# Attention of the x rows: the output of a chunk pair is turned in the middle of the next chunk, and each head's bias table is reloaded behind its own last softmax

**Profiler page.** The page is one execution under the profiler, slowest core; times in us unless marked ns, Lnnn a source line. Parts: engine busy times, 40 slices in busy tenths (PEclk is TensorE's granted clock), DMA queues, the critical chain, the costliest instruction groups (busy, mean ns, idle before and its releaser), DMA issues.

```text
span 3152.2 us, 59947 instructions
## 1 busy us (share of the span) xinstructions
PE 3033.7 (96%) x24403; PEld 2868.0 (91%) x24403; DVE 2058.5 (65%) x2800; ACT 1209.5 (38%) x1606; POOL 115.4 (4%) x210
## 2 busy tenths in 40 slices
PE   6899998998999999999998999999999999999998
PEld 2499998977999899998997999999999999999998
DVE  5832343456666666666338988888888886545556
ACT  4732222223333333334227555454554443222223
POOL 1000001020000000000000000000000001000000
PEclk8899999999999999999999999999999999999999
DMA  8854323234555555556342444444444446333331
GB/s 307 282 163 121 106 78 101 72 123 124 171 160 166 169 160 165 172 157 204 88 112 83 109 109 120 123 123 118 110 110 123 123 122 210 107 121 119 106 112 55
DMA packets 530664, 425.60 MB, mean 135 GB/s; under 512 B 16374, under 2 KB 463034, under 8 KB 529620
## 3 DMA queue, kind: packets, MB, share of 16 engines
q1 hardware_dynamic: 515634, 368.48, 40.4%
q0 software_dynamic: 14848, 54.50, 5.0%
HBM read 395.44 MB, written 32.02 MB: 136 GB/s over the span
## 4 chain that ended last, share of the span: by engine, by line
PE 92%; DVE 4%; ACT 2%; issue 2%; DMA 1%; DVEq 0%; SPq 0%; ACTq 0%
PE X L1809 8%; PE X L1810 7%; PE X L1811 7%; PE Y L1809 6%; PE Y L1810 5%; PE Y L1811 5%; PE Y L2225 4%; PE Y L2227 4%; PE Y L2226 4%; PE X L2225 3%; PE X L2226 3%; PE X L2227 3%; PE BA L1859 2%; PE BA L1845 2%; PE BT L2246 1%
## 5 line engine op out<-in xcount | busy, mean ns | idle before, releaser
L1065 DVE TENSOR_TENSOR wlo<-raw,whi 128x1024 fp32r<-128x1024 f32 x268 | 325.0, 1223 | 478.7 <-ACT whi L673 474.6
L1809 PE MATMUL X<-hH,whi 128*128 128x260 f32 x1824 | 529.5, 290 | 9.4 <-DVE hL L1786 5.5
L1811 PE MATMUL X<-hH,wlo 128*128 128x260 f32 x1824 | 519.9, 285 | 2.4 <-issue 2.4
L1810 PE MATMUL X<-hL,whi 128*128 128x260 f32 x1824 | 520.6, 285 | 0.0
L673 ACT CAST whi<-raw 128x1024 fp32r<-128x1024 f32 x268 | 278.3, 1049 | 534.4 <-PE X L1811 307.8
L1809 PEld LDWEIGHTS X<-hH,whi 128*128 128x128 f32 x1824 | 348.6, 191 | 37.7 <-issue 26.1
L1809 PE MATMUL Y<-hH,whi 128*128 128x260 f32 x1312 | 377.5, 288 | 0.0
L1810 PE MATMUL Y<-hL,whi 128*128 128x260 f32 x1312 | 371.6, 283 | 0.0
L1811 PE MATMUL Y<-hH,wlo 128*128 128x260 f32 x1312 | 370.7, 283 | 0.0
L1811 PEld LDWEIGHTS X<-hH,wlo 128*128 128x128 f32 x1824 | 349.0, 191 | 2.7 <-issue 2.7
L1810 PEld LDWEIGHTS X<-hL,whi 128*128 128x128 f32 x1824 | 348.2, 191 | 0.0
(11 more groups left out here) (552 smaller groups left out, 8347.1 us busy)
## 6 DMA issues: line engine op xcount, KB each, us to landing
raw<-in_w_in SPq DMA_DIRECT2D x164, 512.0 KB, 3.9
raw<-in_w_ada SPq DMA_DIRECT2D x160, 512.0 KB, 3.8
up_raw<-in_w_up SPq DMA_DIRECT2D x88, 512.0 KB, 6.6
raw<-in_w_up SPq DMA_DIRECT2D x88, 512.0 KB, 6.6
up_raw<-in_w_down SPq DMA_DIRECT2D x44, 512.0 KB, 3.6
raw<-in_w_down SPq DMA_DIRECT2D x44, 512.0 KB, 3.5
raw_ada<-in_w_ada SPq DMA_DIRECT2D x32, 512.0 KB, 5.4
raw<-in_w_o SPq DMA_DIRECT2D x32, 512.0 KB, 4.2
```

What stands on the lines that cost most here:

```text
L1065: dve.tensor_tensor(wlo[u.spl], slots[u.slot], whi[u.spl], ALU.subtract).then_inc(w_lo, 1)
L1809: pe.matmul(ps, h, xh, start=first, stop=False)
L1810: pe.matmul(ps, h, xl, start=False, stop=False)
L1811: return pe.matmul(ps, l, xh, start=False, stop=last)
```

**Starting point.**

- the profiled execution's own time: 3153.85 us
- its span: 3152.2 us
- TensorE matmul busy: 3033.7 us (96%)
- VectorE busy: 2058.5 us (65%)
- ScalarE busy: 1209.5 us (38%)
- TensorE's share of the chain that ended last: 92%

**Reference program.**

```python
q, k, v, p, gb, gc, hc, gl = jnp.split(h @ w_in, SPLITS, axis=-1)
...
# dilated_band_attention, for each of three head groups (dilation 1, 4, 16)
s_ = jnp.where(valid, einsum(q, k) * ATTN_SCALE + bias, NEG_INF)
m = jnp.max(s_, axis=-1, keepdims=True)
p = jnp.exp(s_ - m)
l = jnp.sum(p, axis=-1, keepdims=True)
o = einsum(p / l, v)
...
# the three groups weighted by their softmax denominators, which is one softmax over all their keys
combine_groups(outs, lses).reshape(nb, t, ATTN_OUT) @ w_attn_br
```

**Change tried.**

`turn_outputs` of an even chunk moves on TensorE from behind the query-key products of that chunk to behind its `turn_probs`, which is in the middle of the chunk. On VectorE the copy of the turned outputs to `aT` moves from the end of an odd chunk to the next even chunk, behind both weight splits of that chunk; the one of the last query block stays at the end of the pass. TensorE's wait for that copy (`oT_out`), ahead of the product of probabilities and values, is not touched. The bias tables get a semaphore for each head. GpSimd reloads the table of head 0 after the maximum of chunk 6 and that of head 1 after the maximum of chunk 7, and its requests for the sample keys of b = 4 now stand ahead of both reloads.

```diff
--- before.py
+++ after.py
@@ -343,7 +343,8 @@
 
     u_in, u_used, q2_in, s_mm, s_soft, s_exp, p_tr, p_out, o_mm, o_out, oT_tr, oT_out = named(
         "u_in", "u_used", "q2_in", "s_mm", "s_soft", "s_exp", "p_tr", "p_out", "o_mm", "o_out", "oT_tr", "oT_out")
-    c_cp, ks_used = named("c_cp", "ks_used")
+    c_cp, ks_used, u_in1 = named("c_cp", "ks_used", "u_in1")
+    u_in = (u_in, u_in1)
     qB_in, ks_in, vs_in = ([sem(f"{n}{i}") for i in range(2)] for n in ("qB_in", "ks_in", "vs_in"))
 
     bS_in, ss_tr, ss_max, ss_exp, ss_norm, pts_tr, pts_out, vs_mm, vs_out, nv_out, oTs_mm, oTs_out = named(
@@ -538,14 +539,14 @@
                 rows = caches[g][0].rearrange("b (i d) v h e -> b i d v (h e)", d=DIL[g])[b, :, 0, kv, :]
                 gp.dma_start(dst[:, g * 256:(g + 1) * 256], rows).then_inc(done, 16)
 
-        def bias_tables(pair):
-
-            for h in range(2):
+        def bias_tables(pair, heads):
+
+            for h in heads:
                 for g0, n, w, c in ((0, 1, 256, 0), (1, 2, 512, 256)):
 
                     rows = bass.AP(d_table.tensor, (2 * pair + h) * P * G * RW + g0 * RW + P - 1 + 512 - w,
                                    [[G * RW - 1, P], [RW, n], [1, w]])
-                    gp.dma_start(u_bias[:, h, c:c + n * w].rearrange("p (g n) -> p g n", n=w), rows).then_inc(u_in, 16)
+                    gp.dma_start(u_bias[:, h, c:c + n * w].rearrange("p (g n) -> p g n", n=w), rows).then_inc(u_in[h], 16)
 
         def sample_keys(b):
 
@@ -554,7 +555,7 @@
 
         gp.wait_ge(table_st, 16 * HG)
         gp.wait_ge(xT_st, 16)
-        bias_tables(0)
+        bias_tables(0, (0, 1))
         gp.wait_ge(q_st, 16)
         sample_keys(0)
         sample_keys(1)
@@ -569,13 +570,14 @@
             gp.dma_start(out[name[:-1] + "s"][0, :, 0, 1, :, :].rearrange("b h d -> b (h d)"),
                          ns[:, 2 * AW + g * 256:2 * AW + g * 256 + 256]).then_inc(v_st, 16)
         for b in range(2, NS):
-            if b == 4:
-                gp.wait_ge(u_used, 2)
-                bias_tables(1)
+            if b == 5:
+                for h in range(2):
+                    gp.wait_ge(u_used, 2 + h)
+                    bias_tables(1, (h,))
             gp.wait_ge(ks_used, b + 1)
             sample_keys(b)
 
-        gp.wait_ge(u_used, 3)
+        gp.wait_ge(u_used, 5)
         gp.wait_ge(oT_out, 8)
         gp.dma_start(bS, d_bias[:, :, RW:BW].rearrange("h g n -> (h g) n").unsqueeze(0).to_broadcast([NS, HG * G, NK + 1])
                      ).then_inc(bS_in, 16)
@@ -1194,14 +1196,21 @@
                 src = qk[64 * h:64 * h + 64, 0:QCH, qb * P:(qb + 1) * P].rearrange("p (g j) q -> p j g q", j=2)
                 dve.tensor_copy(q2[64 * h:64 * h + 64, h, :, :], src[:, bass.ds(it, 1)].rearrange("p j g q -> p (j g) q")).then_inc(q2_in, 1)
 
+            def turned_outputs(qb):
+
+                dve.wait_ge(oT_tr, it * 4 + (qb + 2))
+                dst = aT[:, bass.ds(it, 1), qb * P:(qb + 1) * P].rearrange("p k t -> p (k t)")
+                dve.tensor_copy(dst, BO[:, P:2 * P]).then_inc(oT_out, 1)
+
             queries(0)
-            dve.wait_ge(u_in, it * 64 + 64)
             for c in range(8):
                 h, qb = c % 2, c // 2
                 m = it * 8 + c
                 wg = [min(qb + 1, 2) * P, (qb + 1) * P, (qb + 1) * P]
                 wide = sum(wg)
                 dve.wait_ge(s_mm, m + 1)
+                if c < 2:
+                    dve.wait_ge(u_in[c], it * 32 + 32)
                 o = 0
                 for g, bank in enumerate((BT, BS, BA)):
                     end = 256 if g == 0 else 256 + 512 * g
@@ -1212,6 +1221,8 @@
                 step(dve.tensor_reduce(mx[:, h:h + 1], sc_p[:, 0:wide], AX.X, ALU.max))
                 step.settle()
                 dve.tensor_scalar(nm[:, h:h + 1], mx[:, h:h + 1], -1.0, None, ALU.mult).then_inc(s_soft, 1)
+                if c >= 6:
+                    dve.sem_inc(u_used, 1)
                 if c < 7:
                     queries(c + 1)
                 lead(U_PC, 16, it, 2 * c)
@@ -1228,6 +1239,8 @@
                     dve.tensor_reduce(dst, prod.rearrange("p (n e) -> p n e", e=DH), AX.X, ALU.add).then_inc(ks_used, 1)
                     dve.wait_ge(ks_used, it * 4 + b + 3)
                 lead(U_PC, 16, it, 2 * c + 1)
+                if c and h == 0:
+                    turned_outputs(qb - 1)
                 pair = PAIR[c % 2]
                 kind, i = ("p", c) if c < 2 else ("chb"[(c - 2) % 3], (c - 2) // 3)
                 if kind in "hb":
@@ -1266,11 +1279,7 @@
                 if h == 0:
                     dve.wait_ge(oT_tr, it * 4 + (qb + 1))
                 dve.tensor_scalar(osb[:, h, :], BO[:, 0:DH], rl[:, h:h + 1], None, ALU.mult).then_inc(o_out, 1)
-                if h == 1:
-                    dve.wait_ge(oT_tr, it * 4 + (qb + 2))
-                    dst = aT[:, bass.ds(it, 1), qb * P:(qb + 1) * P].rearrange("p k t -> p (k t)")
-                    dve.tensor_copy(dst, BO[:, P:2 * P]).then_inc(oT_out, 1)
-            dve.sem_inc(u_used, 1)
+            turned_outputs(NB - 1)
             step.leave(2)
 
         bv = bS.rearrange("p (h g) n -> p h g n", g=G)
@@ -1994,9 +2003,6 @@
                     keys = qk[:, bass.ds(it + (QCH + 2 * g), 1), lo_kb[g] * P:(qb + 1) * P].rearrange("p k t -> p (k t)")
                     ins = pe.matmul(bank[:, 0:(qb + 1 - lo_kb[g]) * P], q2[:, h, g, :], keys, start=True, stop=True)
                 ins.then_inc(s_mm, 1)
-                if c and c % 2 == 0:
-                    turn_outputs(qb - 1)
-
                 blocks = [(g, kb) for g in range(G) for kb in range(lo_kb[g], qb + 1)]
 
                 def turn_probs():
@@ -2004,6 +2010,8 @@
                     for n in range(len(blocks)):
                         t = pe.transpose((BT, BS, BA)[n // 4][:, n % 4 * P:(n % 4 + 1) * P], sc_p[:, n * P:(n + 1) * P], ident)
                     t.then_inc(p_tr, 1)
+                    if c and c % 2 == 0:
+                        turn_outputs(qb - 1)
 
                 chunk(U_PC, 16, it, 2 * c, PAIR[c % 2], free[c % 2], it * 4 + (C_PC + c // 2), between=turn_probs)
                 pe.wait_ge(p_out, m + 2)
```

**Forecast.** TensorE was taken to bound the stage, idle only in short waits between chunks. Terms of -9 + 3.6 + 18 - 2.6 - 4 gave +6 us, so 3160 us, range 3150 to 3169.

**After the run.** The kernel needs nearly the same time, 0.29% more.

The changed kernel took 3166.98 us (median of seven runs, 3162.52 to 3169.92), the kernel before 3155.35 us beside it: a ratio of 1.0029 on record, 95% interval 1.0017 to 1.0040, which is about 9 us slower (the medians alone lie 11.6 us apart, the means 9.9 us). The two profiled executions lie further apart than that: the one of the kernel before ran 3153.85 us, near the low end of its runs, the one of the changed kernel 3169.92 us, the highest of its seven. So the spans (3152.2 and 3168.2 us) are not compared; the attention stage is.

A forecast was written before the change was run, and what follows sets the result against it.

The forecast's parts named there:

- waits for the exponentials, +3.6 and -2.6: Two earlier-started chunks give 3.6 us back; in each pass's last even chunk the copy delay swallows waits, 2.6 us together.
- Gain from the deferred turn: TensorE's wait for normalised outputs before their transpose, 11.7 us in six places: some 9 us go, turns at pass ends stay.
- Part given back as waits for the exponentials: Half chunks started 3.6 us earlier reach the probabilities some 1.8 us too early; two such places give 3.6 us back.
- The new wait for the copy: At even chunks' ends TensorE's output product waits for VectorE's copy behind the second weight split: about 3 us, six places, 18 us.
- The earlier reload of the tables: At the pass boundary, reloading bias tables earlier thins DMA traffic: 4 us of gain estimated, anywhere from none to 9.
- The strongest way to the other side: Bunched DMAs starve TensorE at the boundary, all 10 us go, copy waits cost 1 us each: about 3141 us; faster-by-over-0.3% chance 0.06.

**Why the prediction was right.**

The prediction was 3160 us, slightly slower (from 3150 to 3169); the time was 3166.98 us, 9 us slower than the kernel before by the ratio of 1.0029. That lies in the upper part of the range, and just within the 0.3% to which it gave its largest chance, 0.64. The main cause is the one it named. VectorE copies the turned outputs out of PSUM bank `BO` only behind a weight split that itself waits for the end of the chunk, and TensorE needs the bank at that very moment. TensorE waits 2.6 us for that copy six times, 15.6 us in all, and in the profile each wait is followed by about 3.4 us at half clock. With the copy moved ahead of that split, and everything else of the change kept, the kernel took 3143.91 us, a ratio of 0.9954 instead of 1.0029.

Term by term, as the profiles of the stage show it:

| | predicted, us | measured, us |
|---|---|---|
| waits for `osb` ahead of the turn, removed | -9 | -9.0 (11.7 to 2.7) |
| waits for the exponentials, +3.6 and -2.6 | +1.0 | +1.0 (2.6 to 3.6) |
| waits for the copy, added | +18 | +15.6 (6 of 2.6) |
| slower clock behind waits, within the passes | none | about +5 |
| boundary of the passes, with its slow clock | -4 | -3.5 |
| sum | +6 | +9 |

The last copy of the stage came 10.5 us later in the trace, so about 1 us of that is in none of the terms. It was partly luck that the sum came so close: it had the copy 2.4 us too dear and left out 5 us of slow clock, and the two errors go in opposite directions.

- **Gain from the deferred turn (9 us): right.** The turns in the middle of a chunk wait for nothing any more.
- **Part given back as waits for the exponentials (3.6 us): right.** A chunk that starts earlier reaches its middle before the exponentials are ready, 1.8 us each in two places, and where the new wait delays TensorE the two old waits of 1.3 us vanish.
- **The new wait for the copy (18 us): right in kind, a little too large.** Cast, subtraction and copy took 2.5 us from the start of the cast to the end of the copy, for an estimate of 3 us. Code order decides here, not the work: the copy takes 0.28 us, its input is ready in the middle of the chunk, and in the kernel with the copy ahead of the split it started at 409.99 us, 2 us before the cast at the chunk's end (412.01 us). The Trainium skill, "PSUM — Partial Sum Buffer", section "PSUM bank collisions raise a hardware error", says that TensorE may not write a bank while VectorE reads it in the same partitions, even at other columns; by that the wait for the copy can't simply be dropped although the product and the turned tile lie in different columns of `BO`. No run here tried it.
- **The missing term: the clock.** The sum priced a wait at its length. The trace shows that each of the six 2.6 us waits is followed by a stretch with a mean granted clock of 0.57 to 0.59 over 4 us, about 3.4 us at 1.2 GHz, which is worth 1.7 us each time. The kernel before had 3.4 and 6.8 us of such time inside its two passes, behind its two longest waits of 3.6 us, the changed one 6 x 3.4 us: 10.2 us more of half clock, or 5 us of time. That it comes from the standing still was shown by filling the wait: with 20 useless matmuls in each, the product started no sooner, the slow stretches vanished, and the kernel took 3154.82 us (0.9988), 13 us less than with idle waits, though 10 us had been expected. Standing still is not all that decides: with the turn alone only five of the six waits brought the slow clock, and with the reload alone a wait of 3.6 us brought none. The Trainium skill, "TensorE: Matmul & The Clock Gate", section "HAM oscillation — how this bites in real kernels", tells of a kernel that drops to half clock at every wait for data and pays for it each time. Its waits last about 3 to 5 us. The trace of the changed kernel shows the same with waits of 2.6 us, six times; the two waits without a slow clock do not fit "every".
- **The earlier reload of the tables (a gain of 4 us): right in size, the reason only in part.** VectorE's wait of 7.3 us for the tables was hidden, as said, and the gain lies at the boundary, 3.5 us there. It did not come from the wait of 4.5 us that TensorE shows as "issue" at the start of the second pass: that stayed at 4.4 to 4.9 us in all six kernels, with a DMA share of 0.87 to 0.90 meanwhile in the two that reload between the passes and 0.37 or 0.38 in the four that reload earlier. It came from a second wait of this kind (2.4 us, at a DMA share of 0.99) that went away, and a shorter time at half clock around the boundary (13.6 to 10.2 us). With the reload alone the kernel took 3155.11 us (0.9991, interval 0.9980 to 1.0003), so the gain shows in the trace but is not clear of the noise in the time. What holds TensorE in either wait stays open. One candidate is that it waits for its own program: in each of the eight waits of this kind (six at the start of the pass, two behind it) the trace has one packet of an instruction queue, `q8`, of which the kernel before has 137 in 3152 us. The second wait would then be such a packet slowed by the reload. No run tried that.
- **The strongest way to the other side did not come.** It needed waits of 1 us for the copy and the whole boundary loss gone; the waits were 2.6 us, and most of the boundary stayed.

With the turn alone, the tables reloaded as before, the kernel took 3174.24 us (1.0045): the two parts of the change pull in opposite directions, and the turn is much the larger one.

**What to carry to other kernels.**

When work is deferred past a point, look at what stands in front of it in the new place on every engine: a copy of 0.28 us queued behind a step that waits for the end of a chunk makes its reader wait for all of it, and one line's difference in order was worth 24 us here. Price a wait of TensorE at its length plus the slow clock behind it, as the rows of the kernel show it for waits of that length: 2.6 us here cost about 4.3 us wherever the slow clock followed, which was nearly every time. And a wait that is removed early in a chunk is not all gain, since the next value in the chain (here the exponentials) keeps its own time.

**What the runs showed of the hardware that was not expected.**

- Waits of 2.6 us on a TensorE that had been busy at full clock before them were enough to bring half clock, six times of six in the changed kernel and five of six with the turn alone; the wait of 1.8 us for the exponentials, ending at 443.23 us in the changed kernel, brought none (granted clock 1.00 from 441 to 449 us). Length alone does not decide: with the reload alone a wait of 3.6 us was followed by full clock in the second pass and by half clock in the first.
- Useless matmuls in a wait that is there anyway pay: 20 of 260 columns, 2.56 us in all, turned 1.0029 into 0.9988 without shortening the delay.
- Ahead of the first matmul of the second pass TensorE loses 4.4 to 4.9 us in all six kernels, with a DMA share over that wait of 0.37 as well as of 0.90, and each time one packet of an instruction queue falls into it.
